# Key pages of the decode scores spread over the query tiles as 5, 6, 5, 3, 4, 5, 4 in place of 5, 5, 6, 4, 4, 5, 3

## The chip, the cores and the metric

The kernel runs on one core of a Trainium2 chip. The time is the device time of one execution in microseconds (us); the figure compared is the median of several runs.

## What is computed

One decoder layer is applied to a prompt of 1024 tokens and to 8 sample rows of one token each. Every token is normalised and projected once; of the columns, one group of 8 heads does differential attention (group A) and the other sparse attention. Both outputs are gated, projected, normalised and added. For the prompt, group A of one head is this:

```
s1 = einsum(q1, k1) * scale; s2 = einsum(q2, k2) * scale      # causal
pr = softmax(s1) - lam * softmax(s2)
o  = pr @ v
```

A sample row does the same, with its one query, against 4096 past tokens that lie in 32 pages of 128 tokens, found through a page table, and its own new token. A page of keys holds 128 tokens x 1024 numbers (512 KB), one of values the same, and one of indexer keys 128 x 64.

## The kernel before, in words

The part around the change runs in 9 slots (SLOTS, L572). In slot s the engines work side by side on three things:

- TensorE projects the columns of head s for the prompt (matmuls at L1268, into the banks Z) and makes the prompt attention of head s - 1: per query tile t of 128 tokens (8 of them) the scores (L1301, L1304, into S), the transposes of the probabilities (L1312, into TB) and the product with the values (L1321). Between these stand the value pages of sample row s - 1 (L1340), in an order written out by hand in VALUES.
- VectorE serves the prompt attention: in tile t it first finishes the output of the tile before (`natural`, L1123), then takes the row maxima (`maxima`, L1103 and L1105), and after ScalarE's exponentials it makes the combine (L1112 to L1115), which folds the two softmaxes into one. TensorE's transposes of tile t wait for that combine. In tiles 1 to 4 a round of the prompt's top-k search follows (`update`, 5 small instructions); at the end of tile 4 stands a rotation (`rotate`, L69 to L72).
- Beside that, VectorE and GpSimd make the key scores of sample row s, page by page. A page is multiplied by the query (by VectorE at L983, or by GpSimd at L807 for the pages p with p mod 8 in 2, 5 and 7) and summed per half head by VectorE (L987). GpSimd multiplies the indexer keys (L817), VectorE sums them (L990).

VectorE's `page(s, p)` does the product of page p, unless GpSimd does it, and then the sums of page p - 1 and the indexer sums of p - 1. GpSimd issues the transfers of the key pages (L792) into a ring of 4 buffers: page p + 4 goes where page p was, so it is issued once the sums of page p are done. GpSimd works in page order: its product of page u (if u is one of its own), then the issue of page u + 2, then the indexer product of page u, and after every fourth page it loads page numbers and issues indexer pages (L784).

How many pages VectorE works in each tile is written out by hand in PAGES, one entry for a slot, with one number for a tile. In the slots 1 to 7 one page of a tile (`first`, L1214; in tile 1 two more after the combine) is worked between the maxima and the combine, while ScalarE makes the exponentials; the others follow the combine:

```
maxima(s, t)
first = min(1, PAGES[s][t]) if s < HA else 0
if first:
    pages(s, at, at + first)
combine(s, t)
...
pages(s, at, at + PAGES[s][t] - first)
```

TensorE reaches the transposes of tiles 0 to 3 after the first projection of the tile, those of tiles 4 to 7 half a projection later.

Of the kernel before, what the change touches and what calls it, by code (L numbers as in the profile page):

```python
# [25 lines left out]
HA, HB, HKV = 8, 8, 2  # L26
# [57 lines left out]
def hymba_step(nc, x_prompt, x_sample, p_prompt, p_sample, cache_dk, cache_dv, cache_sk, cache_sv, cache_ik,  # L84
# [16 lines left out]
    with ctx:  # L101
# [470 lines left out]
        SLOTS = HA + 1  # L572
        POOL_PAGES = tuple(p for p in range(NPG) if p % 8 in (2, 5, 7))
        PAGES = {0: (3, 5, 5, 5, 4, 4, 3, 3)}
        PAGES.update({s: (0, 5, 5, 6, 4, 4, 5, 3) for s in range(1, HA)})
        VALUES = ((0, 0, 0, 0), (0, 0, 0, 2)) + ((1, 1, 1, 2),) * 6
        assert sum(map(sum, VALUES)) == NPG
        value_done = [t + 0.25 * (q + 1) for t in range(NT) for q in range(4) for n in range(VALUES[t][q])]
# [1860 lines left out]
```

## Time and profile before

| what | us |
|---|---|
| median of 3 runs | 3790.29 |
| lowest and highest run | 3780.39, 3794.52 |
| the profiled execution, in all | 3805.33 |
| its span in the trace | 3803.5 |
| TensorE busy (share of the span) | 3425.6 (90%) |
| VectorE busy | 1548.6 (41%) |
| ScalarE busy | 817.9 (22%) |
| GpSimd busy | 778.5 (20%) |

The span is the time from the first to the last instruction in the trace; the execution's own time has a little around it. In the rows PE is TensorE, DVE VectorE, ACT ScalarE, POOL GpSimd, SP the queue that issues most transfers. Times are us from the span's start. L1312 is line 1312 of the kernel. The granted clock (PEclk) is the share of 2.4 GHz that TensorE got: 1.00 is 2.4 GHz and 0.50 is 1.2 GHz. A timeline row gives the start, the time taken, the engine, the line, the operation, what is written and read with the shapes, and how many instructions are merged in it; in brackets stands the idle time of that engine just before and what ended it.

### The profile page before, as it was taken

Reading aid. Unit: us, or ns where it says so; the run is one execution under the profiler, and the core shown is the slowest. Engines: PE = TensorE matmul, PEld = TensorE weight load, DVE = VectorE, ACT = ScalarE, POOL = GpSimd, SP = SyncE. Lnnn points to the kernel's source line nnn. Section 1 sums busy time; section 2 is a strip of 40 time slices with the busy share of each in tenths; the row PEclk is TensorE's granted clock in tenths of the full one; section 3 lists DMA queues with packets and bytes.
Section 4 is the critical chain, followed back from the end, with each engine's and each line's share of the span. In section 5 each row is a group of like instructions: output and inputs, shape, how many; then the busy total and the mean of one; then the engine's idle time right before and its main releaser. Section 6 shows DMA issues by size and latency. Waiting matters only on the chain. (4 is left out here: it accounts for less than half of the span.)

```text
span 3803.5 us, 46033 instructions
## 1 busy us (share of the span) xinstructions
PE 3425.6 (90%) x17025; PEld 2297.6 (60%) x17025; DVE 1548.6 (41%) x2771; ACT 817.9 (22%) x1798; POOL 778.5 (20%) x992
## 2 busy tenths in 40 slices
PE   5869999999999999995395999999889999899999
PEld 3657767777776767773244777777744444444443
DVE  2027877777777778655561111111200002311111
ACT  4011324243342424321001222222300001100000
POOL 0005564655646465300003000000000000000000
PEclk9979999999999999997596999999999999999999
DMA  9774686877778687642002111110301111311110
GB/s 347 245 217 147 189 267 222 267 241 238 265 226 273 225 267 242 209 134 84 0 1 67 44 34 28 29 28 6 133 33 45 44 56 34 105 64 46 48 59 22
DMA packets 315387, 497.45 MB, mean 131 GB/s; under 512 B 26145, under 2 KB 211770, under 8 KB 314002
## 3 DMA queue, kind: packets, MB, share of 16 engines
q1 hardware_dynamic: 264656, 339.03, 28.3%
q0 software_dynamic: 46592, 146.84, 11.6%
q10 hardware_dynamic: 3922, 8.65, 0.6%
q8 instruction: 141, 2.31, 0.3%
q14 instruction: 76, 0.62, 0.0%
HBM read 466.55 MB, written 27.90 MB: 130 GB/s over the span
## 5 line engine op out<-in xcount | busy, mean ns | idle before, releaser
L1268 PE MATMUL Z<-W,hT 128*128 128x256 f32 x4608 | 1066.6, 386 | 17.2 <-DMA W<-in_w_in_dram 16.0
L1268 PEld LDWEIGHTS Z<-W,hT 128*128 128x128 f32 x4608 | 864.1, 192 | 175.9 <-issue 46.4
L2163 PE MATMUL S<-W,hT 128*128 128x512 f32 x1408 | 645.1, 596 | 8.5 <-DMA hT<-oT_d 8.5
L2163 PEld LDWEIGHTS S<-W,hT 128*128 128x128 f32 x1408 | 264.6, 190 | 355.8 <-issue 346.2
L987 DVE TENSOR_REDUCE sc<-big 128x16 f32<-128x1024 f32 x256 | 309.5, 1209 | 1.6 <-POOL big L807 1.1
L2163 PE MATMUL Z<-W,hT 128*128 128x512 f32 x640 | 303.6, 592 | 0.0
L983 DVE TENSOR_TENSOR big<-big,qb 128x1024 f32<-128x1024 f32 x160 | 230.7, 1442 | 102.5 <-DMA big<-in_cache_diff_k_dram 100.4
L807 POOL TENSOR_TENSOR big<-big,qb 128x1024 f32<-128x1024 f32 x96 | 230.0, 2396 | 120.1 <-DMA big<-in_cache_diff_k_dram 116.1
L817 POOL TENSOR_TENSOR kprod<-kib,qib 128x256 f32<-128x256 f32 x256 | 214.4, 839 | 44.3 <-DMA small<-zs_d 30.5
L2163 PEld LDWEIGHTS Z<-W,hT 128*128 128x128 f32 x640 | 121.5, 190 | 153.0 <-issue 152.6
L1824 PE MATMUL Z<-W,hT 128*128 128x256 f32 x896 | 208.7, 393 | 0.0
L792 POOL DMA_DIRECT2D big<-in_cache_diff_k_dram x256 | 147.0, 574 | 266.7 <-DVE srel L990 251.6
L1824 PE MATMUL DB<-W,hT 128*128 128x256 f32 x896 | 198.8, 380 | 0.0
L1824 PEld LDWEIGHTS Z<-W,hT 128*128 128x128 f32 x896 | 175.6, 199 | 24.9 <-issue 0.2
L1824 PEld LDWEIGHTS DB<-W,hT 128*128 128x128 f32 x896 | 168.1, 190 | 21.7
L784 POOL DMA_DIRECT2D kib<-in_cache_idx_k_dram x256 | 140.7, 550 | 142.8 <-issue 137.2
L1994 DVE SCALAR_TENSOR_TENSOR vg<-Z,small,vg 128x128 f32<-128x128 f32 x64 | 22.5, 351 | 359.3 <-PE Z L1876 359.2
L882 ACT ACTIVATE vg<-isc,small 128x384 bf16<-128x384 f32 (+1 forms) x186 | 163.9, 881 | 5.0
L1340 PE MATMUL DB<-big,ex 128*4 128x256 f32 (+1 forms) x2112 | 153.8, 384 | 0.0
L896 ACT ACTIVATE e<-S,small 128x256 f32<-128x256 f32 (+7 forms) x128 | 93.6, 736 | 158.9 <-issue 140.4
L1103 DVE TENSOR_REDUCE small<-S 128x1 f32<-128x256 f32 (+7 forms) x128 | 90.7, 750 | 63.8 <-PE S L1304 63.8
L990 DVE TENSOR_REDUCE srel<-kprod 128x4 f32<-128x256 f32 x256 | 104.8, 410 | 12.1 <-POOL kprod L817 11.7
(541 smaller groups left out, 3399.1 us busy)
## 6 DMA issues: line engine op xcount, KB each, us to landing
big<-in_cache_diff_k_dram POOLq DMA_DIRECT2D x256, 512.0 KB, 5.4
big<-in_cache_diff_v_dram SPq DMA_DIRECT2D x256, 512.0 KB, 4.9
W<-in_w_in_dram SPq DMA_DIRECT2D x27, 2048.0 KB, 9.9
W<-in_w_in_dram SPq DMA_DIRECT2D x52, 1024.0 KB, 7.4
W<-in_w_ple_gate_dram SPq DMA_DIRECT2D x16, 1024.0 KB, 5.1
W<-in_w_out_dram SPq DMA_DIRECT2D x12, 1024.0 KB, 5.3
kib<-in_cache_idx_k_dram POOLq DMA_DIRECT2D x256, 32.0 KB, 2.6
hT<-oT_d SPq DMA_DIRECT2D x3, 2048.0 KB, 21.6
```

The lines of the kernel that those rows point to most:

```text
L784: pool.dma_start(kib[:, j % 2, q, :], ci[ds(ids[s, j][q], 1), :, :].rearrange("o p d -> (o p) d")).then_inc(i_rdy[j % 2], 16)
L792: pool.dma_start(ring_k[p % 4], ck[ds(page, 1), :, :].rearrange("o p d -> (o p) d")).then_inc(k_rdy[p % 4], 16)
L807: pool.tensor_tensor(ring_k[u % 4], ring_k[u % 4], qb[:, :], ALU.mult).then_inc(k_mul[u % 4], 1)
L817: pool.tensor_tensor(kprod[:, u % 2, :, :], kib[:, j % 2, :, :], spread(qib[:, h, :], 1, 4), ALU.mult).then_inc(q_rdy[u % 2], 1)
L882: act.activation(junkb(s, r)[:, 0:w], score(t), ACT.Sign, scale=-1.0, bias=thrf[:, t:t + 1], accum_out=ssum[:, t:t + 1]).then_inc(a_cnt, 1)
L983: dve.tensor_tensor(ring_k[p % 4], ring_k[p % 4], qb[:, :], ALU.mult).then_inc(k_mul[p % 4], 1)
L987: dve.tensor_reduce(sc[:, u, :], ring_k[u % 4].rearrange("p (g d) -> p g d", d=64), AX.X, ALU.add).then_inc(k_used[u % 4], 1)
L990: dve.tensor_reduce(srel[:, 4 * j:4 * j + 4, h], kprod[:, u % 2, :, :], AX.X, ALU.add).then_inc(q_free[u % 2], 1)
L1268: mm = pe.matmul(Z[b][:, 0:CW], hT[:, k, t * P:(t + 1) * P], W[:, w, k, :], start=(k == 0), stop=(k == KT - 1))
L1340: mm = pe.matmul(DB[32 * g:32 * g + 4, 0:256], ex[0:r, v, 4 * g:4 * g + 4], ring_v[v % 3][0:r, 256 * g:256 * g + 256], start=(v == 0), sto ...
L1824: mm = pe.matmul(PB[t % 2][:, 0:CW], hT[:, k, t * P:(t + 1) * P], W[:, u, k, :], start=(k == 0), stop=(k == KT - 1))
L2163: mm = pe.matmul(b, hT[:, k, t * P:(t + 1) * P], Wr[:, k, :], start=(k == 0), stop=(k == KT - 1))
```

## The change

One tuple is changed. It holds for the slots 1 to 7, of which each works 32 pages as before.

```diff
         PAGES = {0: (3, 5, 5, 5, 4, 4, 3, 3)}
-        PAGES.update({s: (0, 5, 5, 6, 4, 4, 5, 3) for s in range(1, HA)})
+        PAGES.update({s: (0, 5, 6, 5, 3, 4, 5, 4) for s in range(1, HA)})
```

| tile | 1 | 2 | 3 | 4 | 5 | 6 | 7 |
|---|---|---|---|---|---|---|---|
| pages before | 0-4 | 5-9 | 10-15 | 16-19 | 20-23 | 24-28 | 29-31 |
| pages after | 0-4 | 5-10 | 11-15 | 16-18 | 19-22 | 23-27 | 28-31 |

The first page of each tile is the one worked between the maxima and the combine. Page 10 moves from tile 3 to tile 2, page 19 from tile 4 to tile 5, page 23 from tile 5 to tile 6 and page 28 from tile 6 to tile 7. Pages 10, 23 and 29 are among those that GpSimd multiplies; 11, 16, 19, 20, 24 and 28 are multiplied by VectorE. The order of the pages and GpSimd's own order of work stay as they are.

## Rows read from the trace of the kernel before

**Rows 1.** The page's first line.
```profile
span 3803.5 us, 46033 instructions
```

**Rows 2.** Waits of PE, slots 1 to 7: us in total, times, longest.
```profile
PE TB L1312 <- DVE e L1115: 31.8, 15, 4.3
```

**Rows 3.** Stretches: slots 1 and 3, sum of 1 to 7: us, busy (x), PEclk, DMA, GB/s.
```profile
416.61:593.00 176.39, 163.48 (x1000) 124.36 (x1000) 131.13 (x185) 58.36 (x132) 110.04 (x138) 0.96 0.77 251
...
758.70:924.72 166.02, 159.24 (x1011) 122.42 (x1012) 127.11 (x186) 59.25 (x134) 92.73 (x116) 1.00 0.76 249
...
sum 1173.91, PE 1128.21 PEld 864.21 DVE 889.17 ACT 414.00 POOL 658.92; mean PE 161.17 PEld 123.46 DVE 127.02 ACT 59.14 POOL 94.13
```

**Rows 4.** Timeline of PE, slot 3: first transposes of tiles 3, 4, 5 and 7.
```profile
820.84 0.66 PE L1312 MATMUL TB<-ident,e 128*128 128x128 f32 x4
...
846.83 0.66 PE L1312 MATMUL TB<-ident,e 128*128 128x128 f32 x4 [2.42 <-DVE e L1115]
...
870.83 0.66 PE L1312 MATMUL TB<-ident,e 128*128 128x128 f32 x4 [3.09 <-DVE e L1115]
...
913.88 0.60 PE L1312 MATMUL TB<-ident,e 128*128 128x128 f32 x4
```

**Rows 5.** Timeline of DVE, slot 3: combine of tile 3, pages 11, 12, 19, combine of 7.
```profile
816.98 0.17 DVE L1112 RECIPROCAL small<-small 128x2 f32<-128x2 f32 x1
...
817.44 0.75 DVE L1115 SCALAR_TENSOR_TENSOR e<-e,small 128x512 f32<-128x512 f32 x1
...
822.11 1.30 DVE L983 TENSOR_TENSOR big<-big,qb 128x1024 f32<-128x1024 f32 x1 [3.03 <-DMA big<-in_cache_diff_k_dram]
...
824.46 0.40 DVE L990 TENSOR_REDUCE srel<-kprod 128x4 f32<-128x256 f32 x1
827.15 1.23 DVE L983 TENSOR_TENSOR big<-big,qb 128x1024 f32<-128x1024 f32 x1 [2.29 <-DMA big<-in_cache_diff_k_dram]
...
855.86 2.22 DVE L983 TENSOR_TENSOR big<-big,qb 128x1024 f32<-128x1024 f32 x1 [3.51 <-DMA big<-in_cache_diff_k_dram]
...
910.49 1.28 DVE L1115 SCALAR_TENSOR_TENSOR e<-e,small 128x1024 f32<-128x1024 f32 x1
```

**Rows 6.** Timeline of POOL, slot 3: issue of page 11's transfer, product of page 10.
```profile
815.17 0.59 POOL L792 DMA_DIRECT2D big<-in_cache_diff_k_dram  x1 [1.93 <-issue]
...
819.97 2.35 POOL L807 TENSOR_TENSOR big<-big,qb 128x1024 f32<-128x1024 f32 x1 [3.44 <-DMA big<-in_cache_diff_k_dram]
```

**Rows 7.** Stretches, slots 2 to 7: tile 3's transposes to the end of page 10's sums.
```profile
655.14:660.36 5.22, 3.93 (x3) 1.00 0.79 249
...
sum 29.41, DVE 20.95; mean DVE 3.49
```

**Rows 8.** Timelines of POOL and PE, slot 1: product of page 10, transposes of tile 3.
```profile
483.83 2.35 POOL L807 TENSOR_TENSOR big<-big,qb 128x1024 f32<-128x1024 f32 x1 [3.82 <-DMA big<-in_cache_diff_k_dram]
...
486.70 0.66 PE L1312 MATMUL TB<-ident,e 128*128 128x128 f32 x4
```

**Rows 9.** Timeline of PE, slot 1, tile 0.
```profile
430.07 0.38 PE L1380 MATMUL DB<-ident,small 128*16 128x128 f32 x1 [5.67 <-DVE small L1162]
430.78 0.48 PE L1312 MATMUL TB<-ident,e 128*128 128x128 f32 x1 [0.33 <-DVE e L1115]
431.05 6.19 PE L1268 MATMUL Z<-W,hT 128*128 128x256 f32 x16
...
437.49 3.72 PE L1268 MATMUL Z<-W,hT 128*128 128x256 f32 x16
```

**Rows 10.** Stretches of low clock: us, PE busy (x), PEclk, DMA share, GB/s.
```profile
429.41:436.24 6.83, 5.84 (x15) 0.50 0.68 239
3252.24:3262.47 10.23, 5.06 (x23) 0.50 0.81 298
```

**Rows 11.** Transfers, slot 3: pages 10 and 11, then 14: KB, median us to landing.
```profile
big<-in_cache_diff_k_dram POOLq DMA_DIRECT2D x2, 512.0 KB, 7.4
...
big<-in_cache_diff_k_dram POOLq DMA_DIRECT2D x1, 512.0 KB, 3.9
```

## Prediction

> **What bounds the kernel now.** I read the span first, then the waits of TensorE, the stretches of the seven slots that the change touches, and last the timelines of one slot. The profiled execution has a span of 3803.5 us [rows 1]. Slots 1 to 7, in which VectorE and GpSimd make the decode scores beside TensorE's projections, take 1173.91 us of it together [rows 3]. In them TensorE is the engine in charge: it is busy most of each slot, and nearly all that it waits for is one instruction, VectorE's combine of the two softmaxes at L1115, which the transposes at L1312 need: 31.8 us in 15 waits [rows 2]. The other long wait, 5.67 us, stands once, in tile 0 of slot 1, and 0.33 us of the 15 is there too [rows 9]; the other 14 are one in tile 4 and one in tile 5 of each slot. Slot 3 shows the pattern: no wait at tile 3, 2.42 us at tile 4, 3.09 us at tile 5 [rows 4]. So 31.8 - 0.33 = 31.5 us stand at tiles 4 and 5, and the reader is to see that this is all that earlier combines there could give back, with what the clock loses behind the waits.
>
> **What the clock loses.** After the 5.67 us wait the next sixteen matmuls took 6.19 us, where the same sixteen took 3.72 us a little later [rows 9]; the granted clock was 0.50 (1.2 GHz) in that stretch [rows 10]. That is about 2.5 us on top of the wait. Slot 3, whose granted clock was 1.00, lasts 166.02 us [rows 3]; less 2.42 and 3.09 that is 160.5 us. Seven such are 1123.5; the slots took 1173.9, so 50.4 us are waits and low clock. Less 31.8 and 5.7 us of waits and 2.5 us behind the 5.7, some 10.4 us of low clock belong to the stalls of tiles 4 and 5.
>
> **The change, part by part.** No instruction is added or removed: four pages change their tile in each of seven slots. What counts is which page stands between the maxima and the combine, for one page is always worked there.
>
> Page 10 moves from the head of tile 3 to the end of tile 2. At tile 3 the combine now stands behind page 11 in place of page 10. Page 10 costs VectorE only the sums of page 9. Page 11 needs more: its own transfer, its product on VectorE, and the sums of page 10, whose product GpSimd makes after that transfer has come. In slot 3 VectorE now works page 11 after the combine, and there already it stood 3.03 us waiting for page 11's transfer: product at 822.11, sums over at 824.46 + 0.40 = 824.86 [rows 5]. GpSimd issued that transfer at 815.17 and had itself waited 3.44 us for page 10's, product from 819.97 to 822.32 [rows 6]. Both are paced by GpSimd's own queue and the transfers, in an order that the change leaves alone, and VectorE's earlier page 10 speeds neither, since neither row waits for VectorE. So page 11 comes when it came before, and the combine comes after it. From the reciprocal to the combine's end is 817.44 + 0.75 - 816.98 = 1.2 us [rows 5], so it ends at 826.1, while TensorE is ready at 820.84 [rows 4]: a new stall of 5.2 us. Six slots (2 to 7) have this form: from TensorE's arrival to the end of page 10's sums they take 29.41 us together, 5.22 in slot 2 [rows 7]; with 1.2 us each, 36.6 us. In slot 1 TensorE is ready at 486.70 and page 10's product ends at 483.83 + 2.35 = 486.18 [rows 8]; 1.5 us of sums and 1.2 us of combine from there give 2.2 us, if page 11's transfer is in by then; I take 2.6 us. New stalls: **39 us**. The bounds are 1 us less or more in each slot, 32 and 46.
>
> Tile 4 keeps page 16 at its head, and both orders have worked pages 0 to 15 when it begins. VectorE's delay at tile 3 is swallowed: page 12 waited 2.29 us for its own transfer at 827.15 [rows 5]. The combine of tile 4 stays where it was, at 846.8, while TensorE comes 5.2 us and a slow stretch later than 844.41 [rows 4]. No stall is left there.
>
> Page 19 leaves tile 4, where it cost VectorE 3.51 us of waiting, 2.22 us of product and 1.5 us of sums ahead of tile 5's maxima [rows 5]. It stands ahead of tile 5's combine now, as page 20 did, a product either way, and its transfer is long in. VectorE reaches tile 5 some 7 us sooner and TensorE later: the 3.09 us stall [rows 4] goes too. What is late next is TensorE's own scores, so nothing else appears.
>
> Page 23 at tile 6's head needs no product on VectorE, so its combine is earlier by 1.2 us, at no gain. Page 28 replaces 29 at tile 7's head, 1.2 us more; the combine there ended at 910.49 + 1.28 = 911.8 [rows 5] and TensorE took it at 913.88 without a wait [rows 4], which is the cover of 2.1 us. With that cover gone it would be a stall of under 1 us in each slot. Page transfers that GpSimd issues behind pages 23 and 27 start a few us later and are wanted after the slot's last tiles; SP and its queue are passed by nothing.
>
> So 31.5 us go and 39.2 come: +7.7 us. Stalls of 5 to 7 us have a nearest row in the 5.67 us one with its 2.5 us of slow matmuls [rows 9]: six of these make 15, slot 1's shorter one about 1, against 10.4 before: +5.6. **Sum: +13 us.** Bounds: no slow stretch at all and stalls 1 us shorter, 7.7 - 10.4 - 7 = -10; stalls 1 us longer, each with half of a 6.83 us low stretch [rows 10] lost, 7.7 + 7 + 24 - 10.4 = +28. The profiled execution took 3805.3 us in all, 15 above the median of 3790.3; by it the sum is 3818, and against the median **3803 us**. A measurement of this kernel tells about 0.5%, 19 us, from no change, so the forecast counts as the same.
>
> **Rivals.** *Pages 10 and 11 come in time.* If their transfers landed as fast as page 14's in slot 3, 3.9 us, page 11 would be there at 819.07, its product, the sums and the combine would end 3.9 us later at 823.0, and the stall would be 2.2 us; it is less where GpSimd did not idle 1.93 us before the issue [rows 6]. With 0 to 2.2 in each slot the sum is -42 to -27 us; I take 3753 us. Against it: the two transfers concerned took a median of 7.4 us [rows 11], and nothing ahead of them in the slot moves. The Trainium skill, "DMA: Bandwidth & Descriptors", section on the anatomy of one DMA on the gpsimd path, fits 2.0 us plus the bytes over 436e3, an estimate of 3.2 us for these 512 KB, by which the forecast would come out near this rival. The trace does not agree: none of these took that little. I give it 12 in 100.
>
> *The clock stays low.* After a 9.24 us wait in the last stage the granted clock was 0.50 for 10.23 us, of which TensorE worked 5.06 [rows 10]. If each tile 3 stall, long as it now is, leaves 10.2 us of work at 1.2 GHz, 5.1 us are lost seven times: 36 - 10.4 + 7.7 = +33 us, 3823 us. It decides from stalls at which the low stretch no longer begins inside the stall; the 5.67 us row speaks against it. 10 in 100.
>
> *Tiles 4 and 5 stall as before, and tile 3 as well.* That needs VectorE to be late at tile 4 by as much as at tile 3, so that the 2 to 3 us of transfer waits in tile 3 no longer swallow it: 39 + 16 = +55 us, 3845 us. 4 in 100.
>
> **How the numbers follow.** The forecast has 74 in 100; its own range, -10 to +28, lies mostly under 19, so 58 of it are the same and 16 slower. The early pages give 10 faster and 2 the same, the two others 14 slower. Faster 0.10, same 0.60, slower 0.30. The range reaches from 3782, the forecast's low end with the runs' own spread, to 3822, and leaves out the early pages, the late tiles and a part of the clock's case.
>
> **What would show it.** TensorE's waits for L1115 number about 8 rather than 15, sum to some 39 us, the longest near 7, and all but tile 0's stand at tile 3. Tiles 4 and 5 show none. VectorE waits for page 11's transfer ahead of the combine, and that transfer lands as late after GpSimd's issue as now. Slots 2 to 7 last 168 to 170 us each and slot 1 some 4 us less than before. I am wrong if tile 3 shows no wait, or if waits at tiles 4 and 5 remain beside it.

## The result, and the profile after

| | median us | lowest and highest | runs |
|---|---|---|---|
| before | 3790.95 | 3778.55, 3795.33 | 6 |
| after | 3813.99 | 3809.22, 3818.65 | 6 |

The ratio is 1.0068, with a 95% interval from 1.0048 to 1.0087: the changed kernel is 23 us slower. The 3814 us lie within the range that the prediction gave, 3782 to 3822 us, 11 us above its 3803; but the loss is past the 19 us up to which the prediction took a difference for none.

The profiled execution took 3809.22 us, with this span (the page's first line):

```profile
span 3807.4 us, 46003 instructions
```

TensorE's waits in slots 1 to 7 (us in total, times, longest) answer to [rows 2]:

```profile
PE TB L1312 <- DVE e L1115: 34.5, 8, 7.5
PE TB L1312 <- ACT pT L906: 6.6, 28, 0.2
PE DB L1380 <- DVE small L1162: 5.5, 1, 5.5
```

Eight waits instead of 15, and each is longer. One is the 0.33 us of tile 0 in slot 1; the other seven are tile 3's, one in each slot: 4.01, 5.15, 5.16, 5.96, 3.23, 7.45 and 3.19 us. Tiles 4 and 5 have none. TensorE's timeline, at tiles 3 and 5 of slot 3, answers to [rows 4]:

```profile
826.13 1.11 PE L1312 MATMUL TB<-ident,e 128*128 128x128 f32 x4 [5.16 <-DVE e L1115]
...
827.03 5.07 PE L1268 MATMUL Z<-W,hT 128*128 128x256 f32 x16
...
832.58 3.72 PE L1268 MATMUL Z<-W,hT 128*128 128x256 f32 x16
...
872.09 0.60 PE L1312 MATMUL TB<-ident,e 128*128 128x128 f32 x4
```

VectorE's timeline shows what stands ahead of that combine, as in [rows 5]: page 11's product waits for its transfer, the sums follow, then the combine; the last row is page 12's product.

```profile
822.28 1.23 DVE L983 TENSOR_TENSOR big<-big,qb 128x1024 f32<-128x1024 f32 x1 [3.09 <-DMA big<-in_cache_diff_k_dram]
823.42 1.21 DVE L987 TENSOR_REDUCE sc<-big 128x16 f32<-128x1024 f32 x1
824.55 0.41 DVE L990 TENSOR_REDUCE srel<-kprod 128x4 f32<-128x256 f32 x1
...
825.32 0.75 DVE L1115 SCALAR_TENSOR_TENSOR e<-e,small 128x512 f32<-128x512 f32 x1
...
827.88 1.22 DVE L983 TENSOR_TENSOR big<-big,qb 128x1024 f32<-128x1024 f32 x1
```

That transfer took as long to land as before, 7.9 us beside a median of 7.4 in [rows 11]:

```profile
big<-in_cache_diff_k_dram POOLq DMA_DIRECT2D x1, 512.0 KB, 7.9
```

On the mean of slots 2 to 7 page 11 landed 62.9 us after the slot's start in two profiles of the changed kernel (this one and the second, below), and 63.4 us in three of the kernel before: it comes about when it came before, as the prediction had it.

The stall drags slow matmuls behind it: sixteen took 5.07 us, then 3.72. Two of the low stretches (us, TensorE busy, granted clock), as in [rows 10]; they begin inside the stalls of 5.16 and 7.45 us and end after them:

```profile
823.13:829.96 6.83, 3.83 (x11) 0.50 0.69 247
1321.48:1331.72 10.24, 5.15 (x14) 0.50 0.58 176
```

At half the clock, an estimate of what they cost is half of the busy time in them, 1.9 and 2.6 us. Six of the seven tile 3 stalls brought such a stretch.

So the mechanism is as forecast, but here is the puzzle. The slots, set beside [rows 3] (slot 3, then all seven):

```profile
758.77:925.93 167.16, 160.74 (x1011) 124.18 (x1012) 123.15 (x186) 59.47 (x134) 94.38 (x119) 0.98 0.77 249
...
sum 1173.62, PE 1124.74 PEld 867.80 DVE 880.69 ACT 415.67 POOL 659.32; mean PE 160.68 PEld 123.97 DVE 125.81 ACT 59.38 POOL 94.19
```

They last 1173.62 us against 1173.91 before. In this pair of profiles the change costs nothing in the slots, while the medians are 23 us apart. Either the loss is elsewhere, or one of the two profiles is not typical.

### The profile page after: what moved, and what is told of

Its sections match the earlier page's. It is cut to its first block and busy times, and to the rows that moved or that the text cites. A ratio compares the mean times of both kernels' runs of the same rounds, so it can differ in the third digit from the quotient of the medians.

```text
span 3807.4 us, 46003 instructions
## 1 busy us (share of the span) xinstructions
PE 3425.4 (90%) x16995; PEld 2305.6 (61%) x17025; DVE 1540.5 (40%) x2771; ACT 819.5 (22%) x1798; POOL 778.7 (20%) x992
## 5 line engine op out<-in xcount | busy, mean ns | idle before, releaser
L807 POOL TENSOR_TENSOR big<-big,qb 128x1024 f32<-128x1024 f32 x96 | 238.2, 2482 | 98.3 <-DMA big<-in_cache_diff_k_dram 96.0
L817 POOL TENSOR_TENSOR kprod<-kib,qib 128x256 f32<-128x256 f32 x256 | 206.6, 808 | 38.2 <-DMA small<-zs_d 32.4
L1846 PE MATMUL S<-big,qkT 128*128 (+3 forms) x288 | 91.6, 415 | 21.5 <-ACT qkT L1912 19.9
```

Source lines behind the costliest of these rows:

```text
L807: pool.tensor_tensor(ring_k[u % 4], ring_k[u % 4], qb[:, :], ALU.mult).then_inc(k_mul[u % 4], 1)
L817: pool.tensor_tensor(kprod[:, u % 2, :, :], kib[:, j % 2, :, :], spread(qib[:, h, :], 1, 4), ALU.mult).then_inc(q_rdy[u % 2], 1)
```

## The experiments

In each comparison the runs of the kernel before are taken on the same chip. The tile stalls given are TensorE's waits for the combine, summed over slots 1 to 7; the rows of waits hold 0.3 us of tile 0 besides, and in three runs 0.2 to 0.3 us of tile 2. A split is the tuple of PAGES: how many pages stand in each tile.

### Is the first profile typical?

Three runs without a change of the code: the kernel before twice, the changed kernel once.

> The kernel before, unchanged, for a second profile. Theory (a new stall at tile 3 takes the place of those at tiles 4 and 5): tile 3 has no stall, tiles 4 and 5 together 31.5 us plus or minus 5, slots 1 to 7 about 1174 us. Rival (the 23 us between the medians lie outside the slots, in parts of the kernel that the change does not touch): the slots are again as long as those of the changed kernel, and the span lies under 3795 because a stage before slot 1 or after slot 8 is shorter than in the first profile.

> The changed kernel again, for a second profile on the chip of the one beside it. Theory: tile 3 stalls for 30 to 42 us over the seven slots, tiles 4 and 5 not at all, slots 1 to 7 together 10 to 25 us longer than in the second profile of the kernel before. Rival (the loss is elsewhere): the slots of the two are within 4 us, and some other stage differs by over 10 us.

> The kernel before, unchanged, for a third profile. Theory (in the kernel before a slot stalls at tiles 4 and 5 only where page 10's transfer is issued after the value page of the same moment and lands some 8 us later; where it is issued first it lands in under 4 us and the slot has no stall): every slot is of one of these two kinds, 160 us long without stalls or 164 to 169 with them, and the kind follows the landing of page 10 (under 5 us or over 6). Rival (what a slot does is not tied to that transfer): slots with stalls whose page 10 landed in under 5 us, or without stalls whose page 10 took over 6.

| profile | us | stalls at tiles 3 / 4 / 5 | slots 1 to 7 |
|---|---|---|---|
| before, first | 3805.33 | 0 / 13.8 / 17.7 | 1173.9 |
| before, second | 3793.86 | 0 / 6.8 / 8.5 | 1158.3 |
| before, third | 3792.57 | 0 / 10.8 / 9.8 | 1160.3 |
| after, first | 3809.22 | 34.2 / 0 / 0 | 1173.6 |
| after, second | 3813.37 | 33.1 / 0 / 0 | 1179.2 |

The first profile of the kernel before, from which the prediction was made, is the odd one, and the expectation of 31.5 us within 5 for the second missed by far: 15.3. In the first, all slots stalled; in the second, three slots did not stall at all and lasted 160 us. Two slots of that profile side by side (slots 3 and 4; us, busy times, granted clock):

```profile
753.59:919.31 165.72, 160.77 (x1011) 123.21 (x1012) 129.92 (x186) 59.41 (x134) 92.90 (x115) 0.99 0.75 247
919.31:1079.39 160.08, 158.81 (x1012) 122.58 (x1012) 128.05 (x186) 59.51 (x134) 91.85 (x115) 1.00 0.79 258
```

What differs is the transfer of page 10. Its issues by GpSimd, and SP's of the value pages, in slot 3 and then in slot 4 (of the value pages, the first two go out 0.5 us apart):

```profile
806.66 0.53 POOL L792 DMA_DIRECT2D big<-in_cache_diff_k_dram  x1
...
814.79 2.36 POOL L807 TENSOR_TENSOR big<-big,qb 128x1024 f32<-128x1024 f32 x1 [3.55 <-DMA big<-in_cache_diff_k_dram]
...
971.08 0.54 POOL L792 DMA_DIRECT2D big<-in_cache_diff_k_dram  x1
...
974.87 2.36 POOL L807 TENSOR_TENSOR big<-big,qb 128x1024 f32<-128x1024 f32 x1 [1.22 <-DMA big<-in_cache_diff_k_dram]
```

```profile
806.04 6.09 SPq L695 DMA_DIRECT2D big<-in_cache_diff_v_dram  x3
...
971.76 6.09 SPq L695 DMA_DIRECT2D big<-in_cache_diff_v_dram  x3
```

Their time to landing: the second value page and page 10 of slot 3, then page 10 of slot 4:

```profile
big<-in_cache_diff_v_dram SPq DMA_DIRECT2D x1, 512.0 KB, 4.9
big<-in_cache_diff_k_dram POOLq DMA_DIRECT2D x1, 512.0 KB, 8.0
...
big<-in_cache_diff_k_dram POOLq DMA_DIRECT2D x1, 512.0 KB, 3.7
```

In slot 3 SP's value pages went out at 806.04, 0.6 us ahead of page 10, and page 10 landed 8.00 us after its issue. In slot 4 page 10 went out 0.7 us ahead of them and landed after 3.65 us. Over the 21 slots of the three profiles: in 4 page 10 landed in under 5 us, and those have no stall; in 2 it took 5.7 and 5.9 us, and they stalled for 0.6 and 1.1 us at tiles 4 and 5 together; in 15 it took over 6 us, and they stalled for 3.0 to 5.9 us. No slot falls out of that order, though there is a middle kind that the theory did not have. What moves is GpSimd: in slots 2 to 7 SP's first value page goes out 52.4 us after the slot's start (52.8 in slot 7) in all three profiles, while page 10 goes out at 51.2 to 51.8 in the four slots without stalls and at 52.5 to 54.4 in the others. What makes GpSimd late there was not followed further.

The changed kernel stalls in every slot, whichever goes first. In its slot 2 page 10 landed in 4.1 us, and then page 11, which follows beside the value pages and the store, took 10.5 us; the stall was 5.15 us all the same. The spread of the runs fits that: the 6 of the changed kernel lie within 9.4 us of each other, while 18 runs of the kernel before go from 3776 to 3808 us. That those differ in how many slots stall is likely but not shown, since these runs have no trace. On the mean of the profiles the slots are 1164.2 us before and 1176.4 after, 12 us apart; the two second profiles, taken on one chip, are 20.9 us apart, within the 10 to 25 expected. The rival that puts the loss outside the slots falls: what is left of the span is 2631 us before and 2633 after, on the mean.

### One move at a time

```diff
-(0, 5, 5, 6, 4, 4, 5, 3)
+(0, 5, 6, 5, 4, 4, 5, 3)   # only page 10
+(0, 5, 5, 6, 3, 4, 5, 4)   # only pages 19, 23, 28
```

> Only page 10 is moved, from the head of tile 3 to the end of tile 2 (5, 6, 5, 4, 4, 5, 3). Theory: all of the loss is in this move, so tile 3 stalls for about 34 us as in the changed kernel, tile 4 not at all and tile 5 under 5 us in all, because TensorE then comes there later than VectorE; the time is the changed kernel's within 6 us, ratio to before 1.003 to 1.008. Rival (the later moves of pages 19, 23 and 28 cost the time): ratio under 1.002.

> Only pages 19, 23 and 28 are moved, page 10 stays at the head of tile 3 (5, 5, 6, 3, 4, 5, 4). Theory: no stall at tile 3, 12 to 16 us at tile 4 as before, none at tile 5, where 17.7 us and some 5 us of low clock go: 18 to 25 us less, ratio 0.993 to 0.995. Rival (the later moves cost the time): ratio 1.003 or more.

TensorE's waits with page 10 alone moved:

```profile
PE TB L1312 <- DVE e L1115: 37.7, 9, 7.2
```

and with the later pages alone moved:

```profile
PE TB L1312 <- DVE e L1115: 13.6, 8, 2.5
```

Page 10 alone: 3811.70 us, ratio 1.0051 (1.0029 to 1.0072), tile 3 stalls of 37.2 us, none at tiles 4 and 5. The later pages alone: 3782.02 us, ratio 0.9974 (0.9958 to 0.9990), 13.0 us at tile 4 and none at tiles 3 and 5. So the whole loss is in the move of page 10, and the other three moves, made alone, are a gain. On top of page 10's move they gain nothing that the runs tell (3811.70 us without them, 3813.37 in one run with them on the same chip), for no stalls are left at tiles 4 and 5. The gain was forecast at twice its size, for the reason just found: the 17.7 us at tile 5 were the first profile's, and the others have 8.5 and 9.8.

### Is it page 11 at the head, or page 10 at the end of tile 2?

VectorE reaches tile 3's maxima later in the changed kernel, because page 10's sums stand ahead of them. To tell that from the wait for page 11, tile 3 gets no page ahead of its combine:

```diff
-first = min(1, PAGES[s][t]) if s < HA else 0
+first = min(1, PAGES[s][t]) if s < HA and t != 3 else 0
```

> The changed kernel, but at tile 3 no page stands between the maxima and the combine (page 11 is worked after it). Theory (tile 3 stalls because its combine stands behind page 11): the tile 3 stalls fall from 33 us to under 6 us in all, tile 4 has up to 14 us as in the kernel before, tile 5 none; the time is that of the kernel in which only the later pages are moved, ratio 0.995 to 1.000. Rival (VectorE is late at tile 3 because page 10 stands in tile 2): the tile 3 stalls stay above 20 us and the ratio above 1.003.

```profile
PE TB L1312 <- DVE e L1115: 10.9, 6, 3.2
```

3782.28 us, ratio 0.9974 (0.9957 to 0.9992). Tile 3 keeps 1.6 us of its 33, tile 4 has 8.9, tile 5 none. The stall is page 11's place ahead of the combine; the later arrival alone costs next to nothing.

### A split that helps tile 4 too

Page 10 stays at tile 3's head and page 15 goes to the head of tile 4, a page that asks no product of VectorE:

```diff
+(0, 5, 5, 5, 4, 4, 5, 4)
```

> Page 10 at the head of tile 3, page 15 moved from tile 3 to the head of tile 4, the later pages as in the change (5, 5, 5, 4, 4, 5, 4). Theory: page 15's sums no longer stand ahead of tile 4's maxima and its head page needs no product on VectorE, so tile 4's stalls go as well: under 5 us in all at tiles 3, 4 and 5, slots of 160 to 161 us, ratio 0.989 to 0.994. Rival (tile 4 is late because the transfers of pages 14 and 15 are, wherever the pages stand): tile 4 keeps over 8 us, ratio 0.996 or more.

```profile
PE TB L1312 <- DVE e L1115: 9.1, 5, 3.0
```

3769.69 us, ratio 0.9934 (0.9911 to 0.9956), with 3.0 us at tile 3 (in slot 1) and 5.9 at tile 4, so more was left than the 5 us expected; the profiled execution, 3778.81 us, is the slowest of its six.

> The split 5, 5, 5, 4, 4, 5, 4 again, beside the one with later index pages. Theory: ratio 0.991 to 0.996 as before, stalls at tiles 3 to 5 under 10 us in all. Rival (the first time was a lucky draw of the slots): stalls above 15 us and a ratio above 0.997.

The second time: 3772.52 us, ratio 0.9954 (0.9936 to 0.9971), stalls of 3.3 us at tiles 3 to 5. It holds.

### Sending the key pages first

If the lateness of pages 10 and 11 is behind all of this, it should help to issue them sooner. After every fourth page GpSimd loads the numbers and issues four index pages, and page 10's transfer stands behind that. They are not needed until four pages later. Two steps: first the index pages go behind page 10, then behind page 11 as well (in the first step the test is `h == 0`, and the call stands at the same place):

```diff
+                        if h == 1 and j and j + 1 < NPG // 4:
+                            index_pages(s, j + 1)
                         if h == NI - 1:
...
-                            if j + 2 < NPG // 4:
-                                index_pages(s, j + 2)
-                            elif s + 1 < HA:
+                            if j + 2 >= NPG // 4 and s + 1 < HA:
```

With the changed kernel's split, behind page 10 only:

> The changed kernel with GpSimd's index pages issued one page later, behind the key page and the indexer product at the start of the next four, so that page 10's transfer is issued some 4 us sooner and ahead of the value page. Theory (tile 3's stall is the lateness of pages 10 and 11): both land 3 to 4 us sooner, the tile 3 stalls fall from 33 us to under 15 us, no stalls at tiles 4 and 5, ratio 0.992 to 1.000. Rival (the transfers are limited by what else is moved at that time, however early they are issued): the tile 3 stalls stay above 25 us, ratio 1.003 or more.

```profile
805.61 0.59 POOL L792 DMA_DIRECT2D big<-in_cache_diff_k_dram  x1 [0.83 <-POOL kprod L817]
...
807.54 2.28 POOL L784 DMA_DIRECT2D kib<-in_cache_idx_k_dram  x4 [0.57 <-issue]
809.94 0.54 POOL L792 DMA_DIRECT2D big<-in_cache_diff_k_dram  x1
```

3803.11 us, ratio 1.0029 (1.0015 to 1.0042), tile 3 stalls of 23.0 us, between the two theories. The rows tell why: page 10 now goes at 805.61, but the index pages stand between it and page 11, which goes at 809.94. Counted from the start of slot 3, page 10 went 3.1 us sooner and page 11 only 2.0 us. And slot 3 is the best case: on the mean of slots 2 to 7 page 10 went 3.1 us sooner, page 11 only 0.3 us, and page 11 landed 1.4 us sooner. The experiment had not moved the issue that matters as far as its expectation said.

It does show what the stall follows. In slots 2 to 7 of this profile and of the two of the changed kernel, page 11 landed 60.2 to 64.8 us after the slot's start, and in 16 of these 18 slots the tile 3 stall is that time less 58.0 to 58.5 us: a us of landing is a us of stall. In the other two, the longest, it is 1.3 us more. Behind both:

> The changed kernel with the index pages issued two pages later, behind page 10's and page 11's transfers both. Theory (tile 3's stall ends with page 11's transfer): page 11's is issued some 4 us sooner in the slot as well, lands 3 to 4 us sooner, and the tile 3 stalls come down from the 23 us of the run in which page 10 alone went ahead to under 10 us; tiles 4 and 5 none; ratio 0.990 to 0.998. Rival (page 11 lands when the value pages and the store of that time are through, whenever it is issued): the stalls stay above 18 us, ratio 1.000 or more.

```profile
790.16 0.59 POOL L792 DMA_DIRECT2D big<-in_cache_diff_k_dram  x1 [0.83 <-POOL kprod L817]
...
792.52 0.59 POOL L792 DMA_DIRECT2D big<-in_cache_diff_k_dram  x1 [1.01 <-DVE srel L990]
...
794.45 2.28 POOL L784 DMA_DIRECT2D kib<-in_cache_idx_k_dram  x4 [0.58 <-issue]
797.84 2.35 POOL L807 TENSOR_TENSOR big<-big,qb 128x1024 f32<-128x1024 f32 x1 [1.10 <-DMA big<-in_cache_diff_k_dram]
```

```profile
PE TB L1312 <- DVE e L1115: 2.4, 3, 1.2
```

Page 11 now goes 6.3 us sooner in slot 3 than in the changed kernel, and its transfer takes 6.5 us where it took 7.9; on the mean of slots 2 to 7 it goes 4.3 us sooner and takes 6.3 us where it took 9.1. The tile 3 stalls are 2.0 us in all, and the time is 3761.31 us, ratio 0.9928 (0.9905 to 0.9951), with the very split that had been 23 us too slow. The rival, that the page lands when the other transfers are through whatever the time of its issue, falls.

The two other splits with the same order on GpSimd:

> The fastest split so far (5, 5, 5, 4, 4, 5, 4) with the index pages issued two pages later, behind both key pages. Theory: what is left there, 2.96 us at tile 3 of slot 1 and 5.85 us at tile 4, goes with the earlier transfers: under 3 us in all at tiles 3 to 5, slots of 160 us, ratio 0.988 to 0.993. Rival (the stalls left do not hang on these transfers, or the later index pages stall something new): ratio within 0.002 of page15_again's, or above it.

> The split of the kernel before (5, 5, 6, 4, 4, 5, 3) with the index pages issued two pages later, behind both key pages. Theory (the lateness of pages 10 and 11 is behind the stalls of both splits): the stalls at tiles 4 and 5 go from 15 to 31 us to under 6 us without any change of the split, ratio 0.991 to 0.996. Rival (the split before has too much ahead of tile 4 and 5 whatever the transfers do): over 10 us stay at tiles 4 and 5, ratio 0.996 or more.

For the split before, TensorE's waits and the seven slots (slot 2 and the sum):

```profile
PE TB L1312 <- DVE e L1115: 0.6, 2, 0.3
```

```profile
581.42:741.49 160.07, 158.80 (x1012) 122.56 (x1012) 124.59 (x186) 59.52 (x134) 91.25 (x116) 1.00 0.80 258
...
sum 1130.64, PE 1113.55 PEld 857.47 DVE 888.41 ACT 415.68 POOL 656.86; mean PE 159.08 PEld 122.50 DVE 126.92 ACT 59.38 POOL 93.84
```

With page 15 at tile 4's head: 3760.63 us, ratio 0.9924 (0.9907 to 0.9941), with 1.2 us left at tile 3 of slot 1. With the split before: 3762.25 us, ratio 0.9932 (0.9905 to 0.9958). Once the key pages come in time, the three splits agree within 2 us. These three are the fastest kernels of the study. The rival of the last run, that the split before has too much ahead of tiles 4 and 5 in any case, falls.

## Why the prediction held, and where it did not

- **Tile 3's new stall** held in place, cause and form: one in each slot, behind page 11's transfer, product and sums. Forecast 39 us within 32 to 46, measured 34.2 and 33.1. The slots are less alike than forecast: slots 2 to 7 last 163.4 to 170.3 us where it had 168 to 170. Moving the page away from the combine, and issuing its transfer sooner, each took all but 2 us of the stalls away.
- **Tiles 4 and 5** held: no stall in any slot of the changed kernel. The later arrival of VectorE at tile 3 was swallowed by the wait for page 12, as argued: in slot 3 that page's product, which had waited 2.29 us for its transfer [rows 5], now starts without a wait, at 827.88.
- **Pages 23 and 28** held: no stall at tiles 6 and 7.
- **The stalls that go** is the step that failed: "So 31.5 us go and 39.2 come". The 31.5 us are those of one execution in which every slot had lost the race for page 10's transfer. The other two profiles have 15.3 and 20.6 us, so the mean of the three is 22.5, and against 33.6 come that makes +11 us where the prediction had +7.7. The prediction noted that its execution stood 15 us above the median, and then used the difference only to shift the sum; it was itself a sign that the term was too large.
- **The clock** had the right sign. Half of TensorE's busy time inside the low stretches of the slots is 15.5, 12.8 and 11.3 us in the three profiles before, 13.8 and 20.3 after: a mean of +3.9 where +5.6 was forecast.
- **The sum** was +13 against +23 us. That it comes near the profiles' own terms, +11 and +3.9, is in part luck: the stalls that go were put 9 us too high and those that come 5.6 us too high, and the two misses offset each other. The profiles account for some 14 of it, 12 in the slots and 2 outside; their executions lie a little above the median before and a little below it after. The 9 us left are within what such few profiles leave open, and no cause is claimed for them. The range's low end, 3782 us, is also not what the prediction says it is: 10 us under the median, with the runs' spread, is 3780 or less; nothing hangs on it.
- **The rivals.** The early pages did not come about by the change; the second step on GpSimd made them, and the gain, 26 us, came just under the 27 to 42 that this rival had given. The low clock did not stay on as its rival wanted, with 10.2 us of work at 1.2 GHz behind each stall: the longest low stretches, 10.24 us, stood once in each profile of the changed kernel, began inside the stalls of 7.45 and 7.81 us, and held 5.15 and 4.86 us of work. Tiles 4 and 5 did not stall on top.

## What to carry to other kernels

Work placed between two steps of a critical chain costs what its inputs are late, not only its own instructions: of two pages that differ by 1.2 us on VectorE, one cost the chain 3 to 8 us, because its transfer came later. Where a profiled execution stands well above the median, the stalls in it may not be the typical ones; take a second profile before they are put down as a gain. And before work is dealt out anew around late data, look at what stands ahead of the data on the issuing queue: moving four small transfers behind two large ones made the split almost indifferent.

## What the runs showed of the hardware that was not expected

Which of several 512 KB transfers went first, by some tenths of a us, went with when each landed. In slot 4 of the second profile before, page 10, issued at 971.08, landed after 3.65 us; a value page (972.28), page 11 (972.30) and ScalarE's store (973.08), issued in the next 2 us on three queues, took 9.57, 9.76 and 9.56 us. In slot 3 two value pages were issued at 806.04 and 806.56; the second landed after 4.90 us (the landing of the first, as of the one at 971.76 in slot 4, is not in the trace), and page 10, issued 0.1 us behind it, after 8.00. They did not share alike: the first took about as long as page 14, 3.9 us in [rows 11].

The order alone does not decide it. In the changed split with the index pages behind both key pages, page 10 went out 0.2 to 0.3 us ahead of a value page in five slots (2 to 5 and 7), with page 9 issued 2.2 us ahead of it, and took 6.3 to 7.9 us; the value pages behind it took 5.6 to 7.7. How far ahead a transfer must be, and what the transfers still under way do to it, stays open.

The Trainium skill, "DMA: Bandwidth & Descriptors", in its section on the anatomy of one DMA on the gpsimd path, leads to an estimate of 3.2 us for such a transfer. The rows come near it, at 3.65 us for page 10 where it went first and 3.9 us for page 14, and are far from it for page 10 behind the value pages, at 8.00.
